# A trunk of four FFNs, an RG-LRU and an attention on 8 cores: weight blocks 206 to 309 loaded in pairs

## The diff under test

Blocks 206 to 309 are laid out in pairs in memory (row p of both blocks side by side, 8 KB) and loaded by one DMA of 1 MB into two neighbouring places. A pair takes two places of one array, or the slots 0 and 1, or 2 and 3; the DMA waits for the later of the two to be free. One semaphore, that of the first place, stands for both. The ninth "early", the third "more" and the "last" place have no such neighbour and take no pair. Blocks 310 and 311 are loaded as before.

```diff
--- before.py
+++ after.py
@@ -119,21 +119,52 @@
               "last": [(OUT + 4, N_BLOCKS)]} | {"slot" + str(n): [(LAST_IN_SLOT[n], N_BLOCKS)] * (1 if n in HEAD_SLOTS else 2) for n in range(RING)}
 
 
+PAIRED = range(206, N_BLOCKS - 2 - N_BLOCKS % 2)
+assert len(PAIRED) % 2 == 0
+
+
+def second(b):
+
+    return b in PAIRED and (b - PAIRED.start) % 2 == 1
+
+
+def first_of_two(b):
+
+    return b in PAIRED and (b - PAIRED.start) % 2 == 0
+
+
+def neighbours(place):
+
+    name, n = place
+    if name.startswith("slot"):
+        slot = int(name[-1])
+        return ("slot" + str(slot + 1), 0) if slot % 2 == 0 else None
+    return (name, n + 1) if n % 2 == 0 and n + 1 < len(RAW_PLACES[name]) else None
+
+
 def raw_places():
 
     windows = {(name, n): window for name, list_of in RAW_PLACES.items() for n, window in enumerate(list_of)}
     freed = {place: before for place, (before, _) in windows.items()}
     places = []
     for b in range(N_BLOCKS):
+        if second(b):
+            places.append(neighbours(places[-1]))
+            freed[places[-1]] = b
+            continue
         free = [place for place, (before, until) in windows.items() if (before < 0 or before < b - LEAD) and b < until]
-        places.append(min(free, key=freed.get))
+        if first_of_two(b):
+            free = [place for place in free if neighbours(place)]
+            places.append(min(free, key=lambda place: max(freed[place], freed[neighbours(place)])))
+        else:
+            places.append(min(free, key=freed.get))
         freed[places[-1]] = b
     return places
 
 
 PLACE = raw_places()
 LAST_IN_PLACE = [max((n for n in range(b) if PLACE[n] == PLACE[b]), default=None) for b in range(N_BLOCKS)]
-LOADS = [sum(PLACE[n] == PLACE[b] for n in range(b + 1)) for b in range(N_BLOCKS)]
+LOADS = [sum(PLACE[n] == PLACE[b - second(b)] and not second(n) for n in range(b + 1)) for b in range(N_BLOCKS)]
 
 
 def chunk_ends(f):
@@ -293,6 +324,16 @@
                 slot = int(name[-1])
                 return raw_ring[:, slot + (RING if slot in HEAD_SLOTS else n * RING), :]
             return {"hg": raw_hg, "act": raw_act, "first": raw_first, "more": raw_more}[name][:, n, :]
+
+        def raw_two(b):
+
+            name, n = PLACE[b]
+            if name == "prefix":
+                return h[:, 2 * n:2 * n + 4, :].rearrange("p a s -> p (a s)")
+            if name.startswith("slot"):
+                name, n = "ring", int(name[-1]) + RING
+            of = {"early": raw_early, "ring": raw_ring, "hg": raw_hg, "act": raw_act, "more": raw_more}[name]
+            return of[:, n:n + 2, :].rearrange("p a s -> p (a s)")
 
         bank = [ctx.enter_context(nc.psum_tensor(f"bank{n}", [P, S], F32)) for n in range(8)]
 
@@ -465,6 +506,12 @@
 
         @block.sync
         def _(sp):
+            def load_two(b):
+
+                wait_taken(sp, max(LAST_IN_PLACE[b], LAST_IN_PLACE[b + 1]))
+                sp.dma_start(raw_two(b), weights[b:b + 2, :, :].rearrange("n p c -> (n p c)")
+                             .rearrange("(p c) -> p c", p=P)).then_inc(raw_loaded[PLACE[b]], 16)
+
             def load(b):
                 place = PLACE[b][0]
                 if LAST_IN_PLACE[b] is not None:
@@ -495,7 +542,10 @@
             for t in range(1, DT, 2):
                 sp.dma_start(h[:, t, :], x[:, t, :]).then_inc(x_loaded[t], 16)
             for b in range(1, N_BLOCKS):
-                load(b)
+                if first_of_two(b):
+                    load_two(b)
+                elif not second(b):
+                    load(b)
 
             sp.wait_ge(out_ready, 1)
             sp.dma_start(out[:, OUT_HALVES[0], :], gained[:, 1, OUT_HALVES[0], 0:CHUNK]).then_inc(stored, 16)
@@ -1353,7 +1403,7 @@
                       (lambda k: pe.wait_ge(hg_split, DT + k + 1)) if t == 0 else None, w_used)
 
             def wait_loaded(b):
-                pe.wait_ge(raw_loaded[PLACE[b]], 16 * LOADS[b])
+                pe.wait_ge(raw_loaded[PLACE[b - second(b)]], 16 * LOADS[b])
 
             def gate_up_block(b, n_k, k0, x, dst, cols, ready):
 
@@ -1692,6 +1742,8 @@
     put_rows(KV, inputs["w_kv"])
     put_halves(Q, inputs["attn_w_q"][0], Q_HALVES)
     put_halves(O, inputs["attn_w_o"][0], HALVES[3])
+    pairs = stream[PAIRED.start:PAIRED.stop].reshape(-1, 2, P, BLK)
+    pairs[:] = pairs.transpose(0, 2, 1, 3).reshape(pairs.shape).copy()
     return stream
```

## What the kernel has to compute

```python
D_MODEL, SEQ, DEPTH, CHUNK, D_FF = 1024, 512, 2, 64, 2816

def swiglu(x, w_gu, w_down):
    g, u = jnp.split(x @ w_gu, 2, axis=-1)
    return (jax.nn.silu(g) * u) @ w_down

def reference(x, ffn_norm, ffn_w_gu, ffn_w_down, ...):
    h = x
    for layer in range(DEPTH):
        h = h + 0.5 * swiglu(rmsnorm(h, ffn_norm[layer, 0]), ffn_w_gu[layer, 0], ffn_w_down[layer, 0])
        hn = rmsnorm(h, mix_norm[layer])
        if layer == 0:
            h = h + rg_lru_block(hn, ...)
        else:
            h = h + swa_sink_attention(hn, k_band, v_band, valid, attn_w_q[0], ...)
        h = h + 0.5 * swiglu(rmsnorm(h, ffn_norm[layer, 1]), ffn_w_gu[layer, 1], ffn_w_down[layer, 1])
        if layer == 0:
            k_band, v_band, valid = shared_kv(h, kv_norm, w_kv, pos)
    return rmsnorm(h, final_norm)
```

## The kernel as it stood

| | |
|---|---|
| time, median of 3 runs | 807.86 us (806.85 to 808.14) |
| span of the profiled execution (slowest core, core 2) | 800.6 us |
| spans of the 8 cores in it | 796.2 to 800.6 us |
| TensorE busy | 751.2 us (94%) |
| queue q1 (all weights) | 46,320 packets, 163.99 MB, 61.9% of 16 DMA engines |
| PE's share of the chain that ended last | 84% |
| DMA's share of it | 9% |

### Profiler output for the unedited kernel

How to read it: one execution, slowest core, us unless ns; L and a number is a source line. 1 busy time by engine, 2 the same in 40 slices (tenths; PEclk the granted TensorE clock), 3 DMA queues, 4 the chain that set the end, 5 groups by cost and what they waited for, 6 DMA issues and landing times.

```text
span 800.6 us, 8032 instructions; the slowest of 8 cores (796.2 to 800.6 us)
## 1 busy us (share of the span) xinstructions
PE 751.2 (94%) x3170; PEld 504.8 (63%) x3170; DVE 312.7 (39%) x423; ACT 261.7 (33%) x351; POOL 165.6 (21%) x80
## 2 busy tenths in 40 slices
PE   4999999999999999999999977999999999999774
PEld 3778788888888888878666633788543344632211
DVE  4763212443211443333915667998013112221101
ACT  5642222323221322234316685887000001310001
POOL 0254454445434445433000000000000000000000
PEclk9999999999999999999999988999999999999998
DMA  8973332322332321221871576999999999999993
GB/s 268 334 254 118 117 111 102 106 104 80 106 106 79 106 79 59 74 79 53 272 255 76 185 220 206 279 334 330 333 339 329 340 324 338 324 341 325 342 330 123
DMA packets 47604, 165.74 MB, mean 207 GB/s; under 512 B 6224, under 2 KB 6352, under 8 KB 47568
## 3 DMA queue, kind: packets, MB, share of 16 engines
q1 hardware_dynamic: 46320, 163.99, 61.9%
q10 hardware_dynamic: 1248, 1.25, 0.6%
HBM read 164.96 MB, written 0.26 MB: 206 GB/s over the span
## 4 chain that ended last, share of the span: by engine, by line
PE 84%; DMA 9%; DVE 3%; ACT 2%; issue 2%; SPq 0%; DVEq 0%; ACTq 0%
PE bank L1319 16%; PE bank L1320 16%; PE bank L1321 16%; PE bank L1366 8%; PE bank L1391 8%; PE bank L1405 5%; PE bank L1378 5%; DMA raw_early<-weights_dram 4%; PE bank L1435 4%; DMA raw_hg<-weights_dram 2%; DMA raw_act<-weights_dram 2%; PE bank L1409 2%; PE bank L1480 1%; PE bank L1481 1%; PE bank L1450 1%
## 5 line engine op out<-in xcount | busy, mean ns | idle before, releaser
L1319 PE MATMUL bank<-hg_hi,w_hi 128*128 128x512 f32 x416 | 165.8, 398 | 13.0 <-DVE w_lo L433 10.0
L1320 PE MATMUL bank<-hg_lo,w_hi 128*128 128x512 f32 x416 | 163.7, 394 | 0.0
L1321 PE MATMUL bank<-hg_hi,w_lo 128*128 128x512 f32 x416 | 163.6, 393 | 0.0
L1319 PEld LDWEIGHTS bank<-hg_hi,w_hi 128*128 128x128 f32 x416 | 79.1, 190 | 31.4 <-issue 13.0
L433 POOL TENSOR_TENSOR w_lo<-raw_early,w_hi 128x1024 fp32r<-128x1024 f32 x30 | 74.7, 2494 | 116.3 <-ACT w_hi L540 116.3
L1320 PEld LDWEIGHTS bank<-hg_lo,w_hi 128*128 128x128 f32 x416 | 79.1, 190 | 17.1 <-issue 1.0
L1321 PEld LDWEIGHTS bank<-hg_hi,w_lo 128*128 128x128 f32 x416 | 79.2, 190 | 16.8
L433 POOL TENSOR_TENSOR w_lo<-raw_first,w_hi 128x1024 fp32r<-128x1024 f32 (+1 forms) x27 | 62.8, 2327 | 77.6 <-ACT w_hi L540 77.6
L884 DVE TENSOR_TENSOR tmp<-bank,norms 128x512 f32<-128x512 f32 x44 | 30.1, 690 | 119.8 <-PE bank L1321 119.8
L1319 PE MATMUL bank<-act_hi,w_hi 128*128 128x512 f32 x176 | 68.7, 390 | 1.3 <-DVE act_lo L945 1.3
L1320 PE MATMUL bank<-act_lo,w_hi 128*128 128x512 f32 x176 | 68.5, 389 | 0.0
(11 more groups left out here) (239 smaller groups left out, 976.0 us busy)
## 6 DMA issues: line engine op xcount, KB each, us to landing
raw_early<-weights_dram SPq DMA_DIRECT2D x95, 512.0 KB, 12.1
raw_act<-weights_dram SPq DMA_DIRECT2D x52, 512.0 KB, 10.6
raw_hg<-weights_dram SPq DMA_DIRECT2D x48, 512.0 KB, 15.5
raw_more<-weights_dram SPq DMA_DIRECT2D x30, 512.0 KB, 12.5
raw_first<-weights_dram SPq DMA_DIRECT2D x25, 512.0 KB, 3.2
h<-weights_dram SPq DMA_DIRECT2D x24, 512.0 KB, 14.9
raw_ring<-weights_dram SPq DMA_DIRECT2D x24, 512.0 KB, 16.1
raw_first<-weights_dram SPq DMA_DIRECT2D x8, 384.0 KB, 17.5
```

The source lines that it names most:

```text
L1319: nc.tensor.matmul(dst, hi, x_hi[:, k, :], start=(k == 0), stop=False)
L1320: nc.tensor.matmul(dst, hi, x_lo[:, k, :], start=False, stop=False)
L1321: mm = nc.tensor.matmul(dst, lo, x_hi[:, k, :], start=False, stop=(k == k_tiles - 1))
```

## Expected

The prediction took the weight queue to bound the kernel from about 560 us to 789 us. Of at most 8.6 us saved by fewer packets it took a third, 3 us, giving 805.0 us, range 799.5 to 808.8 us.

## Measured

The edit hardly moved the run time (-0.42%).

The median went from 807.86 us to 804.41 us; the ratio is 0.9958, 95% interval 0.9947 to 0.9969, so 3.4 us (0.42%) less. The forecast was 805.0 us. In a second comparison, in which the kernel before took 804.62 us, the same change gave 0.9942 (0.9927 to 0.9957), with a median of 800.34 us. The ratios compare fast executions alone; in some executions the cores of one die showed a lower granted clock, and the time was 862 us or more.

What follows compares the result with a forecast made beforehand.

Steps and rivals of the forecast that it cites:

- What bounds the kernel late on: From about 560 us the weight queue sets the pace; shortening it after block 206 moves the end by as much.
- The mis-sized term: In the weight queue, a packet costs about 18 ns beside its bytes, estimated from queues q1 and q10.
- The discount: On the paired blocks' saving: memory may be the limit, then nothing is saved; so a third is taken, 3 us.
- its 8.6 us: Most that the paired blocks could save: nine packets fewer, at most 0.16 us per pair, over 52 pairs.
- The sign that the prediction took for a limit in the engines: Rate per busy engine the same at a third of the load (107 at 0.32) as at full load.
- No gap in the queue: Pairs wait for two neighbouring places, three of 37 go unused; over ten blocks loaded ahead at 646 us prevent a gap.
- The end stays fine-grained: At the kernel's end, blocks 310 and 311 stay single; before the change 2.39 us of matmuls follow the last wait.

## Looking back

### Why the prediction was right, and where a term was mis-sized

- **What bounds the kernel late on.** The prediction took the weight queue as the limit from 560 us on, so that a shorter queue moves the end by as much. That held. With rows of 2 KB in the same DMAs the rate fell from 331.5 GB/s ahead of the blocks concerned to 319.0 on them, which makes 6.4 us over their 164 us, and the kernel took 6.6 us more. With the change it rose from 328.9 to 336.9 GB/s (once more from 329.9 to 338.1), which makes 3.9 us (4.0 us), and the kernel took 3.4 us less (4.7 us in a second comparison, on a chip where the kernel before took 804.62 us).
- **The cause is the number of packets.** The main cause of the gain is that each row costs the queue about 8 ns per engine beside its bytes, and rows of 8 KB need half as many. Doubling the rows (2 KB, the DMAs as before) cost 6.6 us for 832 packets per engine, 7.9 ns each (6.6 to 9.2 ns). The change saves 468 per engine: 3.7 us at that price, against 3.4 and 4.7 us measured. The other parts of the change carry less: the new places and waits alone gave a ratio of 0.9994 (0.9983 to 1.0005), and DMAs of 1 MB with rows still of 4 KB gave 0.9988 (0.9977 to 0.9998), 1.0 us. Of that 1.0 us the 52 completions fewer would explain 0.4 us at 7.9 ns each, and 0.3 us lies outside the spans of the cores (first to last instruction), as the time exceeds the slowest span by 1.8 us with DMAs of 1 MB and by 2.1 us without; what causes the 0.3 us isn't known.
- **The mis-sized term.** This step missed. The prediction put a packet's cost beside its bytes at 18 ns, from the slope between two queues of the page (171 ns for 3,540 bytes, about 62 ns for 1,002 bytes). Measured, it is 7.9 ns. The second queue holds small writes to memory and semaphore writes besides loads, and its share of 0.6% is rounded to one digit. The rounding alone leaves 11 to 25 ns; the rest may come from setting two queues with different work against each other. The Trainium skill, "DMA: Bandwidth & Descriptors", section "Why small descriptors are slow (HBM only)", states a fixed cost of about 3 cycles per packet and 32 bytes of metadata per operation. The direction agrees, but our 7.9 ns is measured on whole kernels and includes whatever a shorter row costs at the memory.
- **The discount.** The prediction took a third of its 8.6 us, since the memory might have been the limit. The right reason is another: the rate followed the length of the rows, 319, 332 and 337 to 340 GB/s at 2, 4 and 8 KB, so the memory was not a hard ceiling at 332, and the price per packet was 0.44 of the estimate. That the forecast came so near was luck in part: two errors, a price too high and a discount for a cap that did not bind, nearly cancelled, 3 us forecast and 3.4 us measured. The sign that the prediction took for a limit in the engines, the same rate per busy engine at a third of the load, is also coarse: it read 107 GB/s at a share of 0.32 before (334 at full share) and 112 at 0.35 (320) in the trace after.
- **No gap in the queue.** The prediction held that pairs waiting for two neighbours leave no gap. For blocks 206 to 309 that held: the DMA share was 1.00 in 640 to 780 us (mean of the eight cores), and the new places and waits alone cost nothing measurable. It depends on where the pairs begin. As the pairs pass over three places without a neighbour, the first ones wait at times for three blocks to be used. Where TensorE uses a block in 0.88 us that takes 2.6 us, less than the 3.1 us in which a pair lands. With pairs from block 162 on it fell where a block takes 1.72 us, so pairs were issued 5 us apart and the share fell to 0.85 in 560 to 580 us; the kernel came out at 1.0019 times the time before instead of the 0.993 to 0.994 that the packets saved would have given.
- **The end stays fine-grained.** Only nearly. The matmuls behind the last wait were 2.39 us before and 3.68 us after on seven of eight cores, since the last wait is now for a pair and four blocks instead of two are left behind it. These 1.3 us are already in the measured 3.4 us; no run measured them alone.

What stays open: whether the 8 ns are spent in the DMA engine for each packet or in the memory for each shorter row. Every run that changed the one changed the other. The run meant to hold the DMA size at 512 KB with rows of 8 KB put all of a DMA into half of the partitions, fell to between 227 and 317 GB/s and took 9.5% longer, so it decides nothing here. The 6.6 us for rows of 2 KB, with the DMAs unchanged, and the 0.9988 for 1 MB with rows of 4 KB decide between rows and size without it. What they leave untested is the amount under way: 11.4 MB with the change, 7.6 MB in the run with 1 MB and rows of 4 KB, 6.3 MB before. From 6.3 to 7.6 MB the rate didn't rise, so it is unlikely to be the cause.

### What to carry to other kernels

When the DMA share is 1.00 and TensorE waits for each block, count packets as well as bytes: about 8 ns per packet and engine here, and 3.7 us of the 164 us that the paired blocks take (2.3%) for half the packets. Larger units must not be started while the queue is only just fed by places coming free, and places that a larger unit can't take come off what is loaded ahead; look at the stretch before the bound one, too. Keep all 128 partitions in each DMA when rows are made longer.

### What the runs showed of the hardware that was not expected

- DMAs of 512 KB over 64 partitions with rows of 8 KB moved 227 to 261 GB/s on seven cores and 317 on the eighth, with the engines shown as fully busy, where DMAs over 128 partitions with rows of 4 KB and more moved 328 to 341. The cause is open.
- What is under way at once doesn't go by bytes. From issue to landing it took some 14 us for 512 KB in rows of 2 KB, 19 us for 512 KB in rows of 4 KB, 23 us for 1 MB in rows of 4 KB and 34 us for 1 MB in rows of 8 KB. With 17, 9, 17 and 9 packets per engine and DMA, and a DMA every 1.64, 1.58, 3.17 and 3.12 us by the rates, that is about 145, 108, 123 and 98 packets per engine under way, a factor of 1.5, or 9, 12, 7 and 11 DMAs, a factor of 1.7, while the bytes differ by a factor of 2.6. Whether packets or DMAs set the limit isn't decided by that.
- More bytes under way gave no rate by themselves: 1 MB with rows of 4 KB had 7.6 MB under way (23 us at 331 GB/s) against 6.3 MB before, at 331 against 332 GB/s. The 11.4 MB of the change (34 us at 336 GB/s) were reached only with rows of 8 KB, so that amount isn't tested by itself.
- TensorE's granted clock fell behind waits for pairs: to 0.55 in 782 to 786 us on one core of one execution of the changed kernel, and that core was the slowest, at 803.7 us, where the next took 801.5 us. Before the change the same core kept 1.00 in those 4 us. Since the last DMA wait of that core ended at 781.72 us and its matmuls ran to 795.04 us, some of the gain can be lost there in single executions.
